# Moving loads and writes around the start of two DMA-heavy stages, and spreading row gathers evenly

### What is the reference?

```python
def hier_moe(u, w_group, b_group, w_router, b_router, w1, w3, w2):
    ...
    def expert_block(args):
        xe, e = args
        hid = jax.nn.silu(xe @ w1[e]) * (xe @ w3[e])
        return hid @ w2[e]
    ...

def peer_ffn(h, wq, keys, u_tab, v_tab):
    def chunk(ht):
        ...
        top, pos = lax.top_k(cand, PEER_TOPK)
        eidx = jnp.take_along_axis(cidx, pos, axis=-1)
        g = jax.nn.softmax(top, axis=-1).astype(ht.dtype)
        u = u_tab[eidx]
        v = v_tab[eidx]
        a = jax.nn.gelu(jnp.einsum('thkd,td->thk', u, ht))
        return jnp.einsum('thk,thkd->td', g * a, v)
    ...
```

### Which lines change?

In the experts stage, matrices 5 and 6 are fetched without a wait, 7 once the routing tables are made, 8 once the tokens are scattered (before: all four after the scatter and the first load of scattered tokens). In the PEER layer the hidden rows `H2R` and the places of the raw pieces `RAW` move into words that tile 1 of G holds, so that these loads follow the writing of tile 1 (before: they followed the writing of tile 0, with the third piece after tile 1's third quarter); the split of the hidden rows moves from quad 75 to 78. The first quarter of tile 2 is written whole, and ahead of the rest of the hidden rows (before: its first eighth of 256 KB first, behind them). The dots go evenly at 8 per 7 units over units 4 to 171; the rounds come every 6.5 units from 68 and every 2.25 units from 182 (before: 7.5 from 62 and 2 from 190). The order of the row and output buffers changes with the places.

```diff
     def route_sp(sp):
-
+        fetch_expert(sp, 5)
+        fetch_expert(sp, 6)
+        sp.wait_ge(*R.dv["tables"])
+        fetch_expert(sp, 7)
         sp.wait_ge(*d_scatter.end())
-        sp.wait_ge(*d_x[0]["x", 0])
-        for i in range(5, 9):
-            fetch_expert(sp, i)
+        fetch_expert(sp, 8)
         wait_all(sp, R)
...
-    H2R = at3(o, 8, DT)
+    RAW = [10240 + 2048 * i for i in range(3)]
+    H2R = at3(3 * 2048, 8, DT)
...
-    RAW = [o, o + 2048, 10240]; o += 4096
...
-    EXPS, PICK, TURN, ROWS_AT = 0, (9, 10, 11, 12), 20, 75
+    EXPS, PICK, TURN, ROWS_AT = 0, (9, 10, 11, 12), 20, 78
...
-        DOTS.setdefault(4 + 4 * k // 5 if k < FEW else 56 + 125 * (k - FEW) // 128, []).append(k)
-    WEIGHTS = {56: 0, 182: 1}
-    ROUND = {62 + 15 * r // 2: r for r in range(FEW_ROUNDS)}
-    ROUND.update({190 + 2 * r: FEW_ROUNDS + r for r in range(32)})
-    FOLD = {181: 0, 255: 1}
+        DOTS.setdefault(4 + 7 * k // 8, []).append(k)
+    WEIGHTS = {4 + 7 * FEW // 8 + 1: 0, 4 + 7 * ALL_DOTS // 8 + 1: 1}
+    ROUND = {68 + 13 * r // 2: r for r in range(FEW_ROUNDS)}
+    ROUND.update({182 + 9 * r // 4: FEW_ROUNDS + r for r in range(32)})
+    FOLD = {173: 0, 255: 1}
...
-        sp.wait_ge(*G.ac["g", 31])
+        for m in range(2):
+            sp.wait_ge(*G.ac["g", 32 * m + 31])
+            for q in range(4):
+                write(m, q)
         for q in range(4):
-            write(0, q)
-        for q in range(4):
-            sp.wait_ge(*d_gd[0][q]["g", 0])
+            sp.wait_ge(*d_gd[1][q]["g", 1])
         sp.dma_start(out=H2R, in_=hs[:, :, 0:DT]).then_inc(*d_hl("h"))
-        raw_piece(sp, 0)
-        raw_piece(sp, 1)
+        for c in range(3):
+            raw_piece(sp, c)
         sp.wait_ge(*G.dv["px2"])
...
-        sp.wait_ge(*G.ac["g", 63])
-        for q in range(4):
-            write(1, q)
-        sp.wait_ge(*d_gd[1][2]["g", 1])
-        raw_piece(sp, 2)
         wait_all(sp, G)
         sp.wait_ge(*d_small.end())
+        write(2, 0)
         sp.dma_start(out=H2S, in_=hs[:, :, DT:512]).then_inc(*d_hrest("rest"))
-        sp.dma_start(out=gd[:, 0:8, 256:DT], in_=g_of(2)[:, 0:8, :]).then_inc(*d_first())
-        write(2, 0)
...
         piece(3)
-        sp.wait_ge(*E.ac["split", 2])
-        sp.wait_ge(*d_first.end())
+        sp.wait_ge(*d_gd[0][0]["g", 2])
         for p in range(4):
             g_piece(sp, p)
...
-                ac.wait_ge(*d_gd[1][j // 2]["g", 1])
...
-                elif 8 * g + a == 3:
-                    ac.wait_ge(*d_gd[0][0]["g", 2])
-                elif 8 * g + a == 6:
-                    ac.wait_ge(*d_gd[1][3]["g", 1])
+                elif 8 * g + a in (3, 7):
+                    for q in range(2 if a == 3 else 1, 2):
+                        ac.wait_ge(*d_gd[0][q]["g", 2])
```

More of the change, by code:

```diff
@@ L2631, in build @@
     d_small = dma_counter("small")
-    d_first = dma_counter("first")
     SPL = [alias(2048 * i, 2048) for i in range(5)]
[L2635 to L2642, removed]
+    RAW = [10240 + 2048 * i for i in range(3)]
+    H2R = at3(3 * 2048, 8, DT)
+    o = O_TEMP
+    late = [o + 2 * DT * i for i in range(3)]
+    assert late[-1] + 2 * DT <= o + 2048
+    rows = [o + 2048 + 1024 * i for i in range(6)]
     o = O_TEMP + 128 * SMALL_T
     assert rows[-1] + 1024 == o
-    H2R = at3(o, 8, DT)
+    late += [o + 2 * DT * i for i in range(4)]; o += 8 * DT
+    rows.append(o); o += 1024
+    assert o <= O_TEMP + 128 * 96
+    o = O_TEMP + 128 * 96
     GSL = [o + 2 * DT * i for i in range(4)]; o += 8 * DT
-    RAW = [o, o + 2048, 10240]; o += 4096
     early = [o]; o += 2 * DT
@@ L2666, in build @@
     QUARTER_OF = [0, 0, 0, 1, 1, 2, 2, 3, 3]
-    ROWS_OF = [at(x, 1024) for x in [o, o + 1024] + rows]
+    ROWS_OF = [at(x, 1024) for x in [o, o + 1024, rows[6]] + rows[:6]]
     H2S = at3(o, 8, 512 - DT)
@@ L2976, in write @@
             w = 4 * QUADS_OF[m]
-            a0 = 8 if m == 2 and q == 0 else 32 * q
-            sp.dma_start(out=gd[:, a0:32 * q + 32, 128 * m:128 * m + w], in_=g_of(m)[:, a0:32 * q + 32, :]).then_inc(
+            sp.dma_start(out=gd[:, 32 * q:32 * q + 32, 128 * m:128 * m + w], in_=g_of(m)[:, 32 * q:32 * q + 32, :]).then_inc(
                 *d_gd[m % 2][q]("g", m))
-        sp.wait_ge(*G.ac["g", 31])
+        for m in range(2):
+            sp.wait_ge(*G.ac["g", 32 * m + 31])
+            for q in range(4):
+                write(m, q)
         for q in range(4):
-            write(0, q)
-        for q in range(4):
-            sp.wait_ge(*d_gd[0][q]["g", 0])
+            sp.wait_ge(*d_gd[1][q]["g", 1])
         sp.dma_start(out=H2R, in_=hs[:, :, 0:DT]).then_inc(*d_hl("h"))
-        raw_piece(sp, 0)
-        raw_piece(sp, 1)
+        for c in range(3):
+            raw_piece(sp, c)
         sp.wait_ge(*G.dv["px2"])
```

### Where does the old version spend its time?

One profiled execution on the slowest core, in us unless ns is written; L12 is line 12 of the kernel. 1 busy time (PEld: TensorE's weight loads), 2 busy tenths in 40 slices (PEclk: granted clock), 3 DMA queues, 4 the chain that ended last, 5 costly groups with the idle time before them and its releaser, 6 DMA issues.

```text
span 3011.2 us, 35933 instructions
## 1 busy us (share of the span) xinstructions
PE 2578.4 (86%) x14595; PEld 1968.7 (65%) x14595; DVE 1513.6 (50%) x3252; ACT 838.8 (28%) x1443; POOL 771.0 (26%) x743
## 2 busy tenths in 40 slices
PE   5997888867968778787988874689999999999998
PEld 5684543334744444445866444679999999998887
DVE  3123644554420000004453599969988877864443
ACT  2112321113210000003342115743443333433332
POOL 0001310000010000001000007945555655534442
PEclk8996998988979999997998996889999999999999
DMA  8213501000469999994112200799999999989995
GB/s 320 116 59 143 218 10 53 28 28 31 168 264 422 422 421 422 421 421 166 72 40 101 81 1 0 211 322 399 369 359 377 383 376 348 360 308 358 365 366 214
DMA packets 191769, 718.56 MB, mean 239 GB/s; under 512 B 33192, under 2 KB 69200, under 8 KB 161904
## 3 DMA queue, kind: packets, MB, share of 16 engines
q1 hardware_dynamic: 128624, 489.69, 41.9%
q0 software_dynamic: 62976, 226.52, 19.8%
HBM read 659.65 MB, written 56.11 MB: 238 GB/s over the span
## 4 chain that ended last, share of the span: by engine, by line
PE 66%; DVE 14%; DMA 12%; ACT 3%; issue 3%; POOL 1%; SPq 1%; POOLq 0%; DVEq 0%; ACTq 0%
PE psum L3121 13%; PE psum L3108 11%; DMA arena<-w 8%; PE psum L1518 5%; PE psum L415 5%; PE psum L906 4%; PE psum L2538 4%; PE psum L2038 3%; PE psum L3070 3%; PE psum L1525 2%; PE psum L1131 2%; PE psum L1146 1%; PE psum L2189 1%; DVE arena L790 1%; DMA arena<-v_rows,arena 1%
## 5 line engine op out<-in xcount | busy, mean ns | idle before, releaser
L3121 PEld LDWEIGHTS psum<-rounded,rounded 128*128 128x128 f32 x3072 | 453.4, 189 | 30.0 <-issue 22.6
L3121 PE MATMUL psum<-rounded,rounded 128*128 128x320 f32 x3072 | 462.6, 311 | 7.1 <-DVE rounded L3192 7.1
L3108 PEld LDWEIGHTS psum<-rounded,rounded 128*128 128x128 f32 x3072 | 453.8, 189 | 21.8 <-ACT rounded L3175 13.4
L3108 PE MATMUL psum<-rounded,rounded 128*128 128x320 f32 x3072 | 462.1, 311 | 3.1 <-DVE rounded L3192 3.1
L3057 POOL DMA_INDIRECT arena<-u_rows,arena x192 | 281.0, 1464 | 258.6 <-DVE arena L3225 164.1
L3147 ACT ACTIVATE rounded<-arena 128x1024 fp32r<-128x1024 f32 x256 | 265.5, 1050 | 259.8 <-PE psum L3121 160.3
L1518 PE MATMUL psum<-arena 128*64 128x256 f32 x2048 | 261.5, 420 | 80.6 <-issue 56.2
L3192 DVE TENSOR_TENSOR rounded<-arena,rounded 128x1024 fp32r<-128x1024 f32 x256 | 312.8, 1222 | 26.7 <-ACT rounded L3147 26.4
L1518 PEld LDWEIGHTS psum<-arena 128*64 128x64 f32 x2048 | 184.7, 152 | 169.5 <-issue 119.6
L3057 POOL DMA_INDIRECT arena<-v_rows,arena x192 | 218.8, 1140 | 243.2 <-PE psum L3070 158.1
L1630 DVE COPY arena<-psum 128x256 f32<-128x256 f32 x32 | 13.6, 425 | 443.7 <-PE psum L1571 443.7
(11 more groups left out here) (435 smaller groups left out, 3357.7 us busy)
## 6 DMA issues: line engine op xcount, KB each, us to landing
arena<-w SPq DMA_DIRECT2D x96, 2048.0 KB, 26.5
arena<-uT SPq DMA_DIRECT2D x64, 1024.0 KB
arena<-v SPq DMA_DIRECT2D x64, 1024.0 KB
arena<-wada SPq DMA_DIRECT2D x12, 2048.0 KB
arena<-wp SPq DMA_DIRECT2D x11, 2048.0 KB
arena<-gd SPq DMA_DIRECT2D x64, 320.0 KB
gd<-arena SPq DMA_DIRECT2D x8, 2048.0 KB, 17.6
xb<-arena SPq DMA_DIRECT2D x1, 12032.0 KB, 42.0
```

The costliest lines, as they stand in the source:

```text
L3108: ins = pe.matmul(PS[:, b, 0:DT], w[:, x, k, :], hv[:, y, :], k == 0 and i == 0, k == 7 and i == 2)
L3121: ins = pe.matmul(PS[:, b, 0:DT], w[:, y, x, :], gg[:, z, :], x == 0 and i == 0, x == 7 and i == 2)
```

### What were the times without the change?

| what | us |
|---|---|
| median of 3 runs | 3015.12 (3012.9 to 3018.44) |
| the profiled execution, its time and its span | 3012.9, 3011.2 |
| busy: TensorE, VectorE, ScalarE, GpSimd | 2578.4, 1513.6, 838.8, 771.0 |
| share of hardware and software DMA queues in the span | 41.9%, 19.8% |
| experts stage, first to last | about 867 to 1370 |
| gather stage of the PEER layer | about 1810 to 1977 |
| dense stage | about 1977 to 3011 |

### What did the forecast say?

It took the 16 DMA engines to bound the experts, and TensorE, with the DMA engines close behind, the dense part. Experts -4, dense start +8 and +4, dense middle +8 sum to +16 us: 3031 us, between 3014 and 3047.

### Faster or slower?

The kernel now needs 1.5% more time.

The changed kernel takes 3057.18 us (median, 3054.78 to 3064.16) where the kernel before takes 3014.01: 1.0148 times as long, 95% interval 1.0124 to 1.0173, so about 43 us more. In every ratio of this document the fast runs alone count; one slow execution (7724 us, of the kernel with only the new order of fetches) is left out. The profiled execution of after has a span of 3061.0 us, 49.8 more than before's 3011.2.

The account below looks back on a forecast made before the run.

Parts of the forecast that it names:

- Dense middle: Units 68 to 165 of the dense part: the even spread of dots and rounds costs 8 us, up to 14.
- bandwidth term: Dense middle: 400 GB/s asked where some 386 are to be had, up to 14 us lost, counted as 8.
- The 6 us that the forecast took off: Dense middle: of up to 14 us only 8 counted, since the waits in other phases shrink.
- Experts: Experts stage: matrices 5 to 7 come while DMA engines are nearly idle, worth 15 us, of which 4 us gained.
- Dense start: Start of dense part: hidden rows and first pieces wait for tile 1, 8 us lost; queueing after the second unit, 4 more.
- The rival way: Experts gain their whole 15 us, the dense part swallows its late start in waits: 3003 us; chance of faster 0.10.

### Why the prediction had the direction and missed the size

The forecast was 16 us slower, 3031 us with 3047 as the upper end; the change costs about 43 us. Its main cause is the new spacing of dots and rounds in the dense middle: with the old spacing put back into the changed kernel, the time fell from 1.0148 to 1.0075 of the kernel before, about 22 us, and in the traces the stretch from unit 56 to the end, 30.1 us too long with the new spacing, became 2.6 us shorter than before's. The rest is the late dense start, about 16 us by the timed runs, and the new order of the expert fetches, about 6.

1. *Dense middle, forecast +8 us (at most 14), measured about 22 by the timed runs and 30 in the traces: the term of the sum that was too small.* The demand was worked out as 400 GB/s against some 386 to be had. That the demand is too high held: with the weight pieces of these units halved, all of the loss went away (ratio 1.0062) at 328 GB/s. What failed was the assumption that whatever the DMA engines can move is moved. The gathers go through nine buffers in strict order; a buffer comes free only when VectorE has taken its dot or TensorE its round, and the gather issued then lands 8 to 10 us later. In one turn of this circle in the trace, a round's last row went out 14.1 us after the round before, took 2.0 us to issue and 10 to land, so the round started 26.3 us after the one before it had ended. The new spacing leaves 22.9 on average (6.5 units of 3.52 us). So the changed kernel moved only 365 GB/s, less than before's 370. With a tenth buffer it moved 381 and with dots of half width 382, both at a DMA share of 0.98, and from unit 56 to the end they lost 9.7 and 7.3 us. So at this demand some 20 us of the traces' loss (15 by the timed runs) hung on when buffers come free. What was left is about as large as the bandwidth term that had been forecast; that it is bandwidth was not tested. The nine buffers alone do not make the loss either: with half pieces they cost nothing. The hint was in the profile of before: its v rows already ended waits of TensorE, 5.5 us from 2255 to 2660 us, at 370 GB/s. The 6 us that the forecast took off for shorter waits in other phases came in part: the delay grew by 34.5 us from unit 56 to 174, and 4.4 came back after it.

2. *Experts, forecast -4 us: wrong in sign.* That an earlier refill of the places is worth some 4 us held for two of the matrices: with only 5 and 6 fetched early the kernel took 0.9981 of before's time (0.9965 to 0.9997), and its experts, counted from the scatter, ended 4.4 us sooner. The step that failed is that matrix 7, too, would come while the DMA engines are nearly idle, and it left out what 8 runs against. Matrix 7 starts when the routing tables are made, 2 us after the scatter starts; the median landing of a scatter rose from 4.2 to 10.3 us, and the first load of scattered tokens, now beside matrix 8, took 7.5 to 7.8 us instead of 3.5. TensorE waits for both, 10 us, and the matrices behind 8 start only after its first matmuls: from 875 to 885 us the DMA engines moved 52 GB/s where before they moved 417. So with the new order of fetches alone the kernel took 1.0021 of before's time, some 6 us more. The Trainium skill, "DMA: Bandwidth & Descriptors", section "Issuing engines are not separate DMA queues", has it that transfers started by different engines run on the same 16 DMA engines and interleave. The trace agrees with that, by those 10.3 us against 4.2.

3. *Dense start, forecast +12 us: held.* The first dense matmul came 14.7 us later, 7.1 of them already there when the gather stage began (2.6 from the experts, 4.5 from code that is the same in both); the other 7.6 are the load of the hidden rows and the first pieces behind the writing of tile 1, forecast as 8. At the third unit another 5.4 us went, forecast as 4. By the timed runs, old spacing with the rest of the change (1.0075) less the fetch order (1.0021) leaves about 16 us for the start, within the intervals of both.

4. *The rival way*, that the experts gain 15 us and the dense part swallows its late start, did not occur. Of the 20.1 us of unit 2, 19.7 were still there at unit 56: TensorE waited only 7.1 us in between in the kernel before, and 5.1 in the changed one. (The 3003 us given for this way are not its own sum, as 3015 less 15 is 3000.)

What stays open is why the mixture of gathers and pieces ends at 381 to 382 GB/s while the expert weights move at 422; no run here separates the size of the packets from the mixing of two queues.

### What carries over to other kernels?

When transfers ride along with a stage that almost fills the DMA engines, check two limits: bytes per step against the rate, and the circle of buffers (free, issue, land, use) against the new period. Here the circle held the transfers at 365 GB/s where 381 to 382 were moved once buffers came free sooner. Before a load is moved forward into an idle stretch, see what else is on the DMA engines until it has landed, above all transfers for which TensorE waits: two matrices in the idle stretch were worth 4 to 6 us, the next two cost 10 to 12. Loads whose places lie under data that must first be written out start when that writing ends, and a stage in which TensorE hardly waits keeps the delay to its end.

### What did the runs show of the hardware that was not expected?

A 2 MB load beside eight scatters of 512 KB raised the scatters' median landing from 4.2 to 10.3 us. The DMA engines showed a share of 0.95 at 365 GB/s and still moved 381 to 382 at 0.98 in the same stretch of units once buffers came free sooner: a share of 0.95 did not mean that no more could be had.
